# A decoder trunk on one core: both weight rings with slots 4160 bytes apart instead of 4096, and buffers begun at multiples of 1024 bytes

## The chip, the core and the metric

The kernel runs on one core of one Trainium2 chip. The metric is device time in microseconds (us) of one execution, lower is better. The core's engines are TensorE (PE in the profile, its weight loads PEld), VectorE (DVE), ScalarE (ACT), GpSimd (POOL) and SyncE (SP), which here issues most of the DMAs. A time of the kernel is a median of executions; the profile is of one execution.

## What is computed

The reference is two layers of a decoder trunk on 256 tokens of 1024 values, all float32. Cut to what matters:

```python
for l in range(DEPTH):                                   # DEPTH = 2
    h = rms_norm(x, g_mix[l])
    x = x + hybrid_mixer(h, w_in[l], ..., w_out[l])      # short gated convolution beside an mLSTM
    h = rms_norm(x, g_xattn[l])
    x = x + memory_cross_attention(h, rms_norm(mem, g_mem[l]), w_xq[l], w_xk[l], w_xv[l], w_xo[l])
    h = rms_norm(x, g_ffn[l])
    x = x + peer_ffn(h, w_pq[l], sub_keys[l], u_experts[l], v_experts[l])
return rms_norm(x, g_final)
```

peer_ffn picks, for each token and each of 8 heads, 16 of 16384 experts by a product of two sets of 128 keys, and adds `gate * gelu(u_e . h) * v_e` over them. The kernel computes all 16384 experts for all tokens and multiplies by a gate matrix that is zero where an expert wasn't picked.

## The kernel before

**Weights as slabs.** All weights of a layer lie in HBM as 340 slabs of 128 x 1024 float32 (512 KB), in the order of use: 28 for the input projection, 4 memory keys, 8 output, 4 memory keys, 8 queries, 8 memory values, 8 attention output, 16 expert queries, 128 slabs of u (128 experts each) and 128 slabs of v. With two layers these are 680.

**Three rings.** A slab passes through three rings of four slots each (RING = 4), slot j for slabs j, j + 4, and so on. SyncE loads it into raw[j] (load, L341 to L348). ScalarE copies it to w_hi[j] in the type float32r (L537, L592, L699, L710, L778), which rounds it. VectorE subtracts w_hi[j] from raw[j] into w_lo[j], the rest that the rounding lost (lo_part, L833; first_lo, L917). TensorE then multiplies with both halves, so that the product is nearly that of full float32. Semaphores order this: raw_loaded[j], hi_ready, lo_ready[j], and slab_done when TensorE has finished with the slot. ScalarE's copy of the slab four places on waits for slab_done.

**The products.** In the wide product (wide_chunk, L1315 and L1316) a slab is eight blocks of 128 x 128 weights. For each block k two matmuls accumulate in PSUM: w_hi[j, k] as weights against 512 moving columns (the operand's high and low halves, 256 tokens each, act_2[:, :, k, :], two runs of 1 KB that lie 8 KB apart), and w_lo[j, k] against the 256 columns of the high half. The operand is act_2, or pre_2 (the not yet normalised x) or mem_2 (the memory) in other sections. The last four slabs of u go by slab_product (L1309), three matmuls of 256 columns for each block. Here the ring is read as weights.

In the memory values (memory_values, L1587) and in the expert output (expert_out, L1696, its last four slabs L1718) the ring is read the other way: the weights are 128 x 128 blocks of mem_2 or of the gated activations act_2, and half a slot, 512 contiguous columns of w_hi[j] or w_lo[j], is the moving operand. A slab costs twelve such matmuls.

**The order of a layer** is written out by hand for each engine. From the profile's span start, the first layer: mixer to about 140 us, attention to 240, expert queries to 290, then the experts. Between 305 and 490 us the loop `project` (L1357 on) runs over u slabs while VectorE also finds the top 16 of every token (L1099 to L1179); from 500 to 675 us the u products are mixed with 64 groups of fp16 matmuls that build the gate matrix (L1671); from 697 to 1024 us a loop over four v slabs at a time accumulates the output (L1696), with GpSimd multiplying activations by the gate (L509). The second layer follows in the same way, 1026 us later. Other lines named below: the attention scores (L1569), the subtraction and the rounding of a normalised operand (VectorE L907, ScalarE L582, both from xn into act_2, 128 x 1024), and the first slab's products (L1411).

**Where the buffers lie.** All buffers are placed by hand in one arena, one after another in each partition: `sb` (L161) takes the next free byte and rounds the size up to 32; `at` places a name at an offset; `tmp` (L208) places it inside the 128 KB of `gate`, which is only filled late, so that all buffers of the earlier stages (memT, mem_2, pre_2, zT, xn, sq, qT, ...) lie in there.

Of the kernel before, what the change touches and what calls it, by code (L numbers as in the profile page):

```python
# [23 lines left out]
F32R = mybir.dt.float32r  # L24
# [6 lines left out]
ds = bass.ds  # L31

P = 128
D = 1024
KB = D // P
T = 256
TB = T // P
NMEM = 256
# [30 lines left out]
RING = 4  # L69
# [78 lines left out]
def trunk(nc, x, mem, slabs, params, sub_keys, out):  # L148
    ctx = ExitStack()
    with ctx:  # L150
        base = (nc.sbuf_base + 63) // 64 * 64
        limit = nc.sbuf_usable_end
        ctx.enter_context(nc.sbuf_tensor("arena", [P, (limit - base - 64) // 4], FP32))
        top = [base]

        def at(name, offset, shape, dt=FP32):
            return nc.alloc_sbuf_tensor_at(name, shape, dt, offset=offset)

        def sb(name, shape, dt=FP32):
            size = 4  # L160
            for n in shape[1:]:  # L161
                size *= n
            t = at(name, top[0], shape, dt)
            top[0] += (size + 31) // 32 * 32
            assert top[0] <= limit, name
            return t


        raw = sb("raw", [P, RING, D])
        w_hi = sb("w_hi", [P, RING, KB, P], F32R)  # L170
        w_lo = sb("w_lo", [P, RING, KB, P], F32R)
        x_at = top[0]
        xT = sb("xT", [P, KB, T])
        act_at = top[0]
# [26 lines left out]
        pick_at = at("pick_at", top[0], [P, 2, T // 2, 2], FP16)  # L201
        g_parts = at("g_parts", top[0] + 2 * T * 2, [P, T // 2, PARTS, 2], FP16)
        top[0] += (2 + PARTS) * T * 2
        gated_at = top[0]
        gate = sb("gate", [P, NKEYS, T])


        def tmp(name, kib, shape, dt=FP32):  # L208
            size = 2 if dt in (BF16, FP16) else 4
            for n in shape[1:]:  # L210
                size *= n
            assert kib * 1024 + size <= NKEYS * T * 4, name
            return at(name, gated_at + int(kib * 1024), shape, dt)
# [5 lines left out]
        kT = tmp("kT", 8, [P, K_SLABS, NMEM])  # L219
        v_mem = tmp("v_mem", 24, [P, 2, D])  # L220
        zT = tmp("zT", 32, [P, IN_SLABS, T])
# [305 lines left out]
        def _(act):  # L527
            step = Steps(act, act_step)

            def turn(layer, at0, g, j, evac):  # L530

                act.wait_ge(slab_done, layer * SLABS + at0 + g * RING + j + 1)
                if evac is not None:
                    evac(j, g * RING + j).then_inc(half_out, 1)

                act.wait_ge(raw_loaded[j], (layer * (SLABS // RING) + (at0 // RING + 2) + g) * 16)
                nc.scalar.activation(w_hi[:, j].rearrange("p k c -> p (k c)"), raw[:, j, :],  # L537
                                     ACT.Copy).then_inc(hi_ready, 1)
# [13 lines left out]
            def squares(src):  # L552
                nc.scalar.activation(sq[:], src[:], ACT.Square, scale=D ** -0.5).then_inc(sq_ready, 1)

# [5 lines left out]
            def pre_part(k, g_col):  # L560

                nc.scalar.activation(pre_hi[:, k, :], xT[:, k, :], ACT.Copy,
                                     scale=par[:, g_col + k:g_col + k + 1]).then_inc(pre_hi_ready, 1)

            def x_group(layer, at0, ev, pre=None):

                for n in range(KB):
# [3 lines left out]
                    if pre is not None:  # L571
                        pre_part(n, pre)
                    nc.scalar.activation(sq[:, n, :], xT[:, n, :], ACT.Square, scale=D ** -0.5).then_inc(sq_chunk, 1)
                turn(layer, at0 + RING, 0, RING - 1, None)
# [26 lines left out]
            for layer in range(DEPTH):  # L601
# [196 lines left out]
                def of_x(m):  # L798
                    act.wait_ge(x_ffn, layer * X_PARTS + m + 1)
                    for k in (2 * m, 2 * m + 1):  # L800
                        if last:
                            nc.scalar.activation(sq[:, k, :], xT[:, k, :], ACT.Square, scale=D ** -0.5).then_inc(sq_chunk, 1)
                        else:
# [975 lines left out]
```

## Time and profile before

| | us |
|---|---|
| median of 2 runs | 2074.69 |
| lowest and highest run | 2074.56, 2074.82 |
| the profiled execution: its span, first to last instruction | 2075.4 |
| matmuls busy in it (PE) | 2051.7 (99%) |
| VectorE busy | 1644.9 (79%) |
| ScalarE busy | 1192.1 (57%) |
| GpSimd busy | 338.7 (16%) |

For the profiled execution the span is the time that the profile gives; it lies 0.7 us above the median of the runs. A matmul's duration in the profile runs from its start to the modelled end of its pipeline, so durations of neighbours overlap: the pace of TensorE is the time from one start to the next, or a long piece of uninterrupted matmuls divided by their number. PEclk is the granted share of TensorE's full clock of 2.4 GHz; it is 1.00 in all stretches shown here.

### The profile page before, as it was taken

What the parts mean: (1) busy time and instruction counts of PE and PEld (TensorE: products, weight loads), DVE (VectorE), ACT (ScalarE), POOL (GpSimd) and SP (SyncE); (2) the same over time, 40 slices, a digit from 0 to 9 for tenths busy, and PEclk for the clock granted to TensorE, in tenths of its full rate; (3) what the DMA queues carried; (4) which work ended last, traced back from release to release, by engine and by line L of the source; (5) the groups of instructions that cost most, each with busy time, mean ns of one, the idle gap of its engine ahead of it and who ended that gap; (6) DMA issues with size and microseconds to landing.
All of it is one profiled execution on the core that took longest, in us unless ns stands there. A gap on an engine that the chain in (4) does not pass through costs nothing.

```text
span 2075.4 us, 38360 instructions
## 1 busy us (share of the span) xinstructions
PE 2051.7 (99%) x11544; PEld 1757.1 (85%) x11544; DVE 1644.9 (79%) x3041; ACT 1192.1 (57%) x1901; POOL 338.7 (16%) x342
## 2 busy tenths in 40 slices
PE   8999999999999999999999999999999999999998
PEld 6888888888888888888888888888888898888886
DVE  7786769999998676776788858799999986676676
ACT  6555556667666555555565545566666665555553
POOL 4010110000000433333340101000000003333331
PEclk9999999999999999999999999999999999999999
DMA  6455467776566877777653554577666568777773
GB/s 221 146 163 162 162 203 231 235 234 212 192 196 200 282 242 241 241 241 241 208 187 122 185 180 160 197 229 234 217 215 193 196 211 280 242 243 241 241 241 127
DMA packets 174249, 435.54 MB, mean 210 GB/s; under 512 B 19504, under 2 KB 85040, under 8 KB 173136
## 3 DMA queue, kind: packets, MB, share of 16 engines
q1 hardware_dynamic: 173520, 430.06, 63.8%
q0 software_dynamic: 640, 4.32, 0.6%
q8 instruction: 53, 0.87, 0.2%
q14 instruction: 36, 0.29, 0.0%
HBM read 397.60 MB, written 36.70 MB: 209 GB/s over the span
## 4 chain that ended last, share of the span: by engine, by line
PE 93%; DVE 3%; ACT 1%; DMA 1%; issue 1%; SPq 0%; POOL 0%; DVEq 0%; ACTq 0%
PE ps L1315 33%; PE ps L1696 31%; PE ps L1316 17%; PE ps L1671 3%; PE ps L1587 2%; PE ps L1309 2%; DVE w_lo L833 1%; DMA raw<-slabs 1%; PE ps L1718 1%; PE ps L1612 1%; PE ps L1646 1%; PE ps L1569 1%; DMA h_park<-h_out 0%; ACT w_hi L710 0%; PE ps L1485 0%
## 5 line engine op out<-in xcount | busy, mean ns | idle before, releaser
L833 DVE TENSOR_TENSOR w_lo<-raw,w_hi 128x1024 fp32r<-128x1024 f32 x674 | 836.8, 1242 | 274.3 <-ACT w_hi L778 198.2
L1315 PE MATMUL ps<-act,w_hi 128*128 128x512 f32 x2784 | 988.8, 399 | 0.0
L1316 PE MATMUL ps<-act,w_lo 128*128 128x256 f32 x2784 | 778.2, 280 | 0.0
L1315 PEld LDWEIGHTS ps<-act,w_hi 128*128 128x128 f32 x2784 | 522.9, 188 | 120.4 <-issue 3.3
L1696 PE MATMUL ps<-w_hi,act 128*128 128x512 f32 x1936 | 597.2, 390 | 0.6 <-DVE act L1236 0.6
L1316 PEld LDWEIGHTS ps<-act,w_lo 128*128 128x128 f32 x2784 | 525.7, 189 | 0.1
L778 ACT ACTIVATE w_hi<-raw 128x1024 fp32r<-128x1024 f32 x248 | 263.1, 1061 | 321.9 <-PE ps L1696 311.4
L1696 PEld LDWEIGHTS ps<-w_hi,act 128*128 128x128 f32 x1936 | 363.6, 188 | 76.9 <-DVE act L1236 1.4
L1696 PE MATMUL ps<-w_lo,act 128*128 128x512 f32 x968 | 377.1, 390 | 0.0
L509 POOL TENSOR_TENSOR h_in<-h_in,gate 128x256 f32<-128x256 f32 x250 | 235.3, 942 | 446.4 <-DMA h_in<-h_park 446.2
L710 ACT ACTIVATE w_hi<-raw 128x1024 fp32r<-128x1024 f32 x248 | 261.1, 1053 | 0.0
L1696 PEld LDWEIGHTS ps<-w_lo,act 128*128 128x128 f32 x968 | 181.8, 188 | 37.4
L537 ACT ACTIVATE w_hi<-raw 128x1024 fp32r<-128x1024 f32 x168 | 177.2, 1055 | 44.2 <-PE ps L1316 26.1
L1236 DVE TENSOR_TENSOR act<-h_in,act 128x256 fp32r<-128x256 f32 x250 | 186.3, 745 | 6.3 <-ACT act L766 6.3
L716 ACT ACTIVATE h_out<-h_out 128x256 f32<-128x256 f32 x248 | 103.2, 416 | 117.8 <-DVE h_out L1086 116.3
L706 ACT ACTIVATE h_out<-ps 128x256 f32<-128x256 f32 x248 | 94.7, 382 | 131.2 <-PE ps L1316 119.1
L501 POOL DMA_DIRECT2D par<-params x2 | 1.2, 593 | 785.2 <-DVE hot_row L1215 785.2
L1086 DVE TENSOR_TENSOR h_out<-h_out,ps 128x256 f32<-128x256 f32 x248 | 102.3, 412 | 17.1 <-ACT h_out L706 16.9
L766 ACT ACTIVATE act<-h_in 128x256 fp32r<-128x256 f32 x250 | 100.4, 401 | 13.5 <-POOL h_in L509 13.3
L1215 DVE TENSOR_TENSOR hot_row<-row_is,g_parts 128x512 f16<-128x512 f16 x256 | 96.7, 420 | 0.0
L1315 PE MATMUL ps<-pre,w_hi 128*128 128x512 f32 x224 | 79.9, 398 | 0.0
L746 ACT ACTIVATE gate<-ps 128x512 f32<-128x512 f32 x128 | 70.4, 591 | 7.1 <-PE ps L1671 7.1
(261 smaller groups left out, 1830.4 us busy)
## 6 DMA issues: line engine op xcount, KB each, us to landing
raw<-slabs SPq DMA_DIRECT2D x680, 512.0 KB, 4.2
h_park<-h_out SPq DMA_DIRECT2D x256, 128.0 KB, 2.1
h_in<-h_park SPq DMA_DIRECT2D x250, 128.0 KB, 3.9
memT<-mem POOLq DMA_DIRECT2D x2, 1024.0 KB, 6.2
skT<-sub_keys POOLq DMA_DIRECT2D x2, 1024.0 KB, 7.1
x_park<-xT SPq DMA_DIRECT2D x2, 1024.0 KB, 5.7
xT<-x_park SPq DMA_DIRECT2D x2, 1024.0 KB, 7.7
xT<-x SPq DMA_DIRECT2D x4, 256.0 KB, 6.3
```

The costliest lines, as they stand in the source:

```text
L509: nc.gpsimd.tensor_tensor(h[:, n:n + 1, :], h[:, n:n + 1, :], gate[:, ds(g * RING + j, 1), :], ALU.mult).then_inc(gated_ready, 1)
L537: nc.scalar.activation(w_hi[:, j].rearrange("p k c -> p (k c)"), raw[:, j, :], ACT.Copy).then_inc(hi_ready, 1)
L710: nc.scalar.activation(w_hi[:, j].rearrange("p k c -> p (k c)"), raw[:, j, :], ACT.Copy).then_inc(hi_ready, 1)
L716: nc.scalar.activation(slot, slot, ACT.Gelu).then_inc(act_evac, 1)
L766: nc.scalar.activation(hi[:, j:j + 1, :], h[:, j:j + 1, :], ACT.Copy).then_inc(ga_hi_ready, 1)
L778: nc.scalar.activation(w_hi[:, j].rearrange("p k c -> p (k c)"), raw[:, j, :], ACT.Copy).then_inc(hi_ready, 1)
L833: nc.vector.tensor_tensor(w_lo[:, j].rearrange("p k c -> p (k c)"), raw[:, j, :], w_hi[:, j].rearrange("p k c -> p (k c)").bitcast(FP32), ...
L1086: nc.vector.tensor_tensor(slot, slot, ps[:, n % RING:n % RING + 1, 0:T], ALU.add).then_inc(u_sum, 1)
L1236: nc.vector.tensor_tensor(lo[:, j:j + 1, :], h[:, j:j + 1, :], hi[:, j:j + 1, :].bitcast(FP32), ALU.subtract).then_inc(ga_ready, 1)
L1315: nc.tensor.matmul(ps[:, j, :], w_hi[:, j, k, :], a[:, :, k, :], start=(k == 0), stop=False)
L1316: return nc.tensor.matmul(ps[:, j, hi * T:hi * T + T], w_lo[:, j, k, :], a[:, hi, k, :], start=False, stop=(k == KB - 1))
L1696: last = nc.tensor.matmul(ps[:, 2 * b + half, :], a[:, j, b * P:(b + 1) * P], w[:, j, 4 * half:4 * half + 4, :].rearrange("p k c -> p (k c)"),
```

## The change

The arena begins at the next multiple of 1024 bytes instead of 64; a slot of w_hi and of w_lo is 1024 + 16 numbers long, of which the first 1024 are used; and gate begins at a multiple of 1024. The raw ring keeps its 4096 bytes a slot. No instruction is added, removed or moved: on each of the five engines the sequence of instructions, with their shapes and waits, is that of before. What changes is the addresses that they carry.

```diff
+LINE = 1024
+SLOT_GAP = 16
...
-        base = (nc.sbuf_base + 63) // 64 * 64
+        base = (nc.sbuf_base + LINE - 1) // LINE * LINE
...
-        w_hi = sb("w_hi", [P, RING, KB, P], F32R)
-        w_lo = sb("w_lo", [P, RING, KB, P], F32R)
+        w_hi = sb("w_hi", [P, RING, D + SLOT_GAP], F32R)[:, :, 0:D].rearrange("p r (k c) -> p r k c", k=KB)
+        w_lo = sb("w_lo", [P, RING, D + SLOT_GAP], F32R)[:, :, 0:D].rearrange("p r (k c) -> p r k c", k=KB)
...
         top[0] += (2 + PARTS) * T * 2
+        top[0] = (top[0] + LINE - 1) // LINE * LINE
         gated_at = top[0]
```

The free memory of a partition begins at byte 16481, so the start addresses come out as follows (bytes in a partition):

| buffer | before | modulo 1024 | after | modulo 1024 |
|---|---|---|---|---|
| raw, four slots 4096 apart | 16512 | 128 | 17408 | 0 |
| w_hi, slots 0 to 3 | 32896 | 128 each | 33792 | 0, 64, 128, 192 |
| w_lo, slots 0 to 3 | 49280 | 128 each | 50432 | 256, 320, 384, 448 |
| xT, with hot_cols, hot_rows, h_out, early | 65664 | 128 | 67072 | 512 |
| act_2, with h_in and y_nat | 73856 | 128 | 75264 | 512 |
| ident, ones, tri, iota, par and other constants | 90240 on | 640 (ident at 128) on | 91648 on | 384 more (modulo 1024) |
| gate, and all that lies in it (mem_2, pre_2, zT, xn, ...) | 95424 | 192 | 97280 | 0 |

The two rings of 4 x 4160 bytes end at 512 modulo 1024, and so the buffers between them and gate begin there.

## Rows read from the trace of the kernel before

**Rows 1.** The page: its span, and busy time of each engine.
```profile
span 2075.4 us, 38360 instructions
...
PE 2051.7 (99%) x11544; PEld 1757.1 (85%) x11544; DVE 1644.9 (79%) x3041; ACT 1192.1 (57%) x1901; POOL 338.7 (16%) x342
```

**Rows 2.** The chain that ended last: shares of the span by engine and by line.
```profile
PE 93%; DVE 3%; ACT 1%; DMA 1%; issue 1%; SPq 0%; POOL 0%; DVEq 0%; ACTq 0%
PE ps L1315 33%; PE ps L1696 31%; PE ps L1316 17%; PE ps L1671 3%; PE ps L1587 2%; PE ps L1309 2%; DVE w_lo L833 1%; DMA raw<-slabs 1%; PE ps L1718 1%; PE ps L1612 1%; PE ps L1646 1%; PE ps L1569 1%; DMA h_park<-h_out 0%; ACT w_hi L710 0%; PE ps L1485 0%
```

**Rows 3.** The same chain in order of time: start us, us, what.
```profile
188.42 11.21 PE ps L1587 x48
...
624.50 0.94 PE ps L1671 x16
674.00 11.52 PE ps L1309 x96
...
696.75 326.74 PE ps L1696 x1440
...
1213.82 11.19 PE ps L1587 x48
```

**Rows 4.** Stretches, L1315 alone: us, PE (xinstructions), PEld, granted clock, DMA share, GB/s.
```profile
310.00:480.00 170.00, 170.00 (x491) 92.06 (x491) 1.00 0.72 229
1335.00:1505.00 170.00, 170.00 (x482) 90.51 (x482) 1.00 0.70 224
160.00:179.00 19.00, 19.00 (x55) 10.16 (x54) 1.00 0.76 244
1185.00:1204.00 19.00, 19.00 (x56) 10.28 (x55) 1.00 0.76 241
```

**Rows 5.** A stretch, all engines: PE, PEld, DVE, ACT, POOL busy (xinstructions), clock, DMA.
```profile
310.00:480.00 170.00, 170.00 (x982) 148.67 (x982) 160.45 (x516) 109.53 (x187) 0.00 (x0) 1.00 0.72 229
```

**Rows 6.** L833 and L710 by line, expert stretch; L833, output: ns min/median/max.
```profile
L833 DVE TENSOR_TENSOR w_lo<-raw,w_hi x60: 1211/1223/1227, 311.1 to 477.1; 128x1024 fp32r<-128x1024 f32 x60
...
L710 ACT ACTIVATE w_hi<-raw x61: 1050/1052/1056, 310.1 to 479.2; 128x1024 fp32r<-128x1024 f32 x61
...
L833 DVE TENSOR_TENSOR w_lo<-raw,w_hi x119: 1211/1226/1795, 700.1 to 1019.2; 128x1024 fp32r<-128x1024 f32 x119
```

**Rows 7.** Groups by line and shape: xcount | busy us, mean ns | idle before, releaser.
```profile
L1315 PE MATMUL ps<-act,w_hi 128*128 128x512 f32 x2784 | 988.8, 399 | 0.0
L833 DVE TENSOR_TENSOR w_lo<-raw,w_hi 128x1024 fp32r<-128x1024 f32 x674 | 836.8, 1242 | 274.3 <-ACT w_hi L778 198.2 <-ACT w_hi L537 44.9 <-ACT w_hi L710 18.7
...
L1696 PE MATMUL ps<-w_hi,act 128*128 128x512 f32 x1936 | 597.2, 390 | 0.6 <-DVE act L1236 0.6
...
L778 ACT ACTIVATE w_hi<-raw 128x1024 fp32r<-128x1024 f32 x248 | 263.1, 1061 | 321.9 <-PE ps L1696 311.4 <-DMA raw<-slabs 10.4
...
L1696 PE MATMUL ps<-w_lo,act 128*128 128x512 f32 x968 | 377.1, 390 | 0.0
...
L1315 PE MATMUL ps<-pre,w_hi 128*128 128x512 f32 x224 | 79.9, 398 | 0.0
...
L1315 PE MATMUL ps<-mem,w_hi 128*128 128x512 f32 x128 | 46.1, 403 | 0.0
...
L1587 PE MATMUL ps<-w_hi,mem 128*128 128x512 f32 x128 | 41.4, 399 | 0.0
...
L1587 PE MATMUL ps<-w_lo,mem 128*128 128x512 f32 x64 | 25.3, 395 | 0.0
...
L907 DVE TENSOR_TENSOR act<-xn,act 128x1024 fp32r<-128x1024 f32 x16 | 19.2, 1220 | 0.0
...
L582 ACT ACTIVATE act<-xn 128x1024 fp32r<-128x1024 f32 x16 | 16.5, 1056 | 15.9 <-DVE xn L899 15.9
```

**Rows 8.** DMA issues: what, engine, operation, xcount, KB each, median us to landing.
```profile
raw<-slabs SPq DMA_DIRECT2D x680, 512.0 KB, 4.2
```

**Rows 9.** Waits by engine and line: us in total, times, longest us.
```profile
ACT w_hi L778 <- DMA raw<-slabs: 10.4, 4, 3.2
```

## The prediction

> **What bounds the kernel now.** I read the page first for the share of each engine. The profiled execution spans 2075.4 us, 0.7 us above the median of the runs shown (2074.69); all sums below are made against 2075.4. TensorE's matmuls cover 2051.7 us of it [rows 1], so only 23.7 us are left in which it does nothing. The chain that ended last says the same from the other side: 93% of it is PE, and almost all of that is three lines, the two matmuls of the wide products (L1315, L1316) and the expert output (L1696) [rows 2]. The question is therefore at what pace TensorE works, and whether that pace hangs on the addresses that the change moves.
>
> A busy time of pipelined matmuls doesn't give a pace; long uninterrupted pieces of the chain do [rows 3]. 1440 expert-output matmuls of 512 columns take 326.74 us: 226.9 ns each. 96 of the 256-column matmuls of L1309 take 11.52 us: 120.0 ns each. The difference, 106.9 ns for 256 columns, is 2.4 columns per ns, one for each clock at the granted 1.00 (2.4 GHz). So 512 columns cost 213.3 ns, and some 13.4 ns a matmul go to something else; at 256 columns the same 13.3 ns remain. In the wide products I count pairs: a window of 170 us also catches one matmul that began some 0.4 us before it, so 491 of L1315 in the first layer are 170.4 / 491 = 347.0 ns for 512 + 256 columns, which is 320 and 2 x 13.5 [rows 4]. The same code at the same addresses in the second layer has 482: 353.5 ns. So there are two rhythms, 6.5 ns apart for a pair, and the address doesn't choose between them, for it is the same in both layers. It is not one layer's habit either: 19 us of the query slabs hold 55 in the first layer and 56 in the second, the opposite way round, and one pair in 19 us is what 6.5 ns make.
>
> Behind TensorE stands VectorE. In the same stretch of the experts it is busy 160.45 of 170 us, 94%; ScalarE 109.53 [rows 5]. Both share the rings: ScalarE writes w_hi from raw, VectorE writes w_lo from raw and w_hi. Their operations are steady: the rounding on ScalarE 1050 to 1056 ns, the subtraction on VectorE 1211 to 1227 [rows 6]. While GpSimd also works, in the output stage, the slowest subtraction takes 1795 ns, but its median stays at 1226.
>
> **The change part by part.** The instructions stay the same, in the same order, on all five engines, with the same waits; only start addresses move. So no instruction or wait enters the sum, and each price is a change of duration.
>
> The base and the rounding ahead of gate: raw goes from 128 to 0 in its block of 1024 bytes, everything between the rings and gate from 128 to 512 (constants by the same 384), and the gate area from 192 to 0. These moves differ from the ring's own in one way that I can look up in the trace of before: the gate area lies 64 bytes off the rest, modulo 128. There are ready comparisons. VectorE's subtraction from xn, in that area, into act takes 1220 ns (L907) against 1242 for the ring's group, disturbed ones included; ScalarE's copy of the same size 1056 (L582) against 1061 in the output stage (L778) [rows 7] and the 1050 to 1056 above. So for VectorE and ScalarE a shift by 64 bytes costs nothing that these rows show: 0, within about 10 ns x 674 operations, and that would be hidden, as the idle 6% of VectorE in its tightest stretch is 10 us in 170 us, some 160 ns for each of its 60 subtractions. The outer bound is the 1795 ns: if half of the subtractions in both expert stretches took that long (30 x 0.57 = 17 us in 170), VectorE would need 177 in 170, some 7 us more in each layer's stretch. I take 0.
>
> The transfers into raw are 512 KB and land after 4.2 us in the median [rows 8]; ScalarE waited for them only 10.4 us in total, in four places [rows 9]. Source and destination runs stay 4096 bytes long. I take 0; doubling the landing waits would cost at most 10 us.
>
> The 64 bytes between the slots: slots 0 to 3 of w_hi begin at 0, 64, 128 and 192 in their 1024-byte block, w_lo at 256 to 448. TensorE reads them as weights in the wide products and as moving columns in the output stage. Before, both operands lay at multiples of 512 from each other there, and every such distance kept the same pace over 1440 matmuls. What a distance of 64 does, one place shows: the memory values (L1587) stream the same ring slots, but their weights lie in the gate area. 48 of them take 11.21 us in the first layer and 11.19 in the second, 233.3 ns each; the output stage takes 226.9 [rows 3]. That is 6.4 ns more, in both layers. It may be the price of the 64 bytes, or the same two-rhythm effect, caught the same way twice. Bounds for a matmul with a slot at an odd multiple of 64: +6.4 ns above, and below, if the other 13.3 ns have an address in them, down to the 5.4 ns that the fp16 gate matmuls keep (16 of 128 columns in 0.94 us, 58.8 each, of which 53.3 are columns) [rows 3]. I take 0, the row nearest in kind: L1696, whose operands lay at many distances without any effect.
>
> The Trainium skill's page "SBUF — State Buffer", section "Who interferes with whom", says that PE and ACT never wait on anyone at the memory; by that rule L1587 couldn't be slowed by where its weights lie and the sum would be 0 as taken. The 233.3 against 226.9 is what speaks against relying on it.
>
> Sum: 0 on TensorE, 0 on VectorE and ScalarE, 0 on the queues: 2075.4, which is 2074.7 on the scale of the runs; I say 2075.0.
>
> **The rivals.**
>
> Slower, by the ring's own odd slots. The mechanism: TensorE needs one more 6.4 ns step whenever one of its two operands begins 64 bytes off the other modulo 128, as L1587 does. Slots 1 and 3 of both rings are then affected, in half of the work: of 3136 pairs of the wide products [rows 7] 1568, with two matmuls, 3136 x 6.4 = 20 us; of 2904 output matmuls 1452 x 6.4 = 9 us. The gate area comes into line with slots 0 and 2, which gives back at most 192 x 6.4 = 1 us. Full price +28, 2103; if only weights or only columns count, +9 to +20, so I set it at 2094. It decides the sign from the first odd slot whose matmuls start 233 ns apart. For it: the two equal rows in both layers. Against: the wide products change by the same 6.5 ns with no change of address.
>
> A new rhythm. The addresses don't matter, or matter only through the moment at which a stage falls into step, and the stages draw again. Best: the second layer's expert stretch of about 185 us (some 525 pairs) goes to the short rhythm, -3.4, and the shorter sections with it, -7 in all: 2068. Worst: all 3136 pairs run long, +20, less the some 7 us that are lost already: 2088.
>
> Faster: the 13.3 ns are a collision of the two streams that TensorE reads, all of which begin at multiples of 512 from each other, and the shift parts them. With 5.4 left, 7.9 are gained: 2904 x 7.9 = 23 us in the output stage, and 3136 x 15.8 = 50 us in the products, where VectorE, busy 94%, stops it at 6% of 347, 20 ns, so that it isn't the limit yet. Together -73: 2002. Against it: the constant is the same to 0.3 ns for 256 and 512 columns, for one run of columns and for two runs 8 KiB apart, and for all distances in steps of 512. By the Trainium skill's page "TensorE: Matmul & The Clock Gate", section "Wait — 56ns, not 53.3ns?", back-to-back matmuls cost only about 2.5 ns beside their columns; by that figure an estimate of the gain is 2904 x 10.9 + 3136 x 21.7, about 100 us, or 1976; no row of fp32r here shows such a pace.
>
> That the change doesn't do what it says is true in part: only raw and gate begin at multiples of 1024; xT and act begin at 512. It makes no case of its own, since the rows above price both.
>
> **How the numbers follow.** No effect, within 3 us (2072 to 2078): 0.50. New rhythm, 2068 to 2088: 0.24. Odd slots, 2084 to 2103: 0.18. Collision removed, about 2002: 0.08. The range leaves out most of the last case and the upper part of the third: 2066 to 2096. A difference of 2%, 41 us, is about what a measurement of this kernel can tell from no change. Only the collision case goes beyond it on one side: 0.07, as part of it falls short. On the other side stands the odd-slot case at double price, with VectorE's bound on top: 0.03. The rest is 0.90.
>
> **What would show it.** Right: 1440 matmuls of L1696 in 326 to 327 us; pairs of the wide products at 347 or 353 ns, with no difference between even and odd slots; subtraction and rounding at 1.22 and 1.05 us. L1587 tells most: if it falls to 227 while the rest stays, the address mattered only there; if it stays at 233, the address never did. Wrong: odd slots at 233 or more in L1696 and even ones at 227 (slower case); any expert-output pace under 224 (faster case); VectorE's subtraction above 1.3 us with TensorE waiting for w_lo in the expert stretch.

## The result, and the profile after

The changed kernel takes 2090.84 us (median of 2 runs, 2090.69 to 2090.98) against 2074.69 (2074.56 to 2074.82). The ratio is 1.0072 with a 95% interval of [1.0055, 1.0089]: slower by 0.7%, some 16 us. That lies inside the range given (2066 to 2096), but 16 us above the forecast, outside its own 2072 to 2078, and where the odd-slot rival stood (2084 to 2103).

The page of the changed kernel: its span, busy time of each engine, and the shares of the chain that ended last (lines are 3 higher than before: L1318 and L1319 are the wide products, L1699 the expert output).

```profile
span 2089.3 us, 38360 instructions
...
PE 2065.6 (99%) x11544; PEld 1758.6 (84%) x11544; DVE 1675.9 (80%) x3041; ACT 1192.2 (57%) x1901; POOL 371.8 (18%) x342
...
PE 90%; DVE 5%; ACT 2%; DMA 1%; issue 1%; POOL 0%; SPq 0%; ACTq 0%; DVEq 0%
PE ps L1699 32%; PE ps L1318 31%; PE ps L1319 15%; PE ps L1674 3%; DVE w_lo L836 2%; PE ps L1590 2%; PE ps L1312 2%; PE ps L1721 1%; DMA h_park<-h_out 1%; PE ps L1615 1%; PE ps L1649 1%; PE ps L1572 1%; ACT w_hi L713 1%; DMA raw<-slabs 1%; DVE pick L1174 1%
```

Span less busy PE is 2089.3 - 2065.6 = 23.7 us, as it was before, 2075.4 - 2051.7 [rows 1]. TensorE doesn't wait longer for anyone. All of the 13.9 us by which the two profiled spans differ is TensorE at work, at a slower pace. (The other 2 us of the 16 lie between the profiled execution of before and the median of its runs; the last point of the section on the prediction comes to that.)

The same chain in order of time (start us, us, what):

```profile
186.69 11.12 PE ps L1590 x48
...
674.75 11.39 PE ps L1312 x96
...
697.84 333.07 PE ps L1699 x1440
...
1221.38 11.12 PE ps L1590 x48
```

These answer to [rows 3]. The same 1440 matmuls took 326.74 us before and take 333.07 now: 231.3 ns each in place of 226.9. In the second layer it is 343.96 us for 1488, again 231.2. The memory values (L1590) fell a little, from 233.4 to 231.7; the 256-column matmuls (L1312) from 120.0 to 118.6.

Stretches, L1318 alone: us, PE (xinstructions), PEld, granted clock, DMA share, GB/s.

```profile
310.00:480.00 170.00, 170.00 (x488) 91.42 (x487) 1.00 0.71 230
1335.00:1505.00 170.00, 166.56 (x477) 89.41 (x477) 1.00 0.69 228
```

Before, the layers held 491 and 482 [rows 4], one in the short rhythm and one in the long. Now both lie in between: 170.4 / 488 = 349.2 ns a pair, and (166.56 + 0.4) / 477 = 350.0. The mean of the two layers is hardly different from before, 349.6 against 350.2. The clock is granted at 1.00 throughout.

Where the 13.9 us come from, then: 2 x 1488 output matmuls, each 4.4 ns longer, are 13.1 us. Over the pairs of the wide products that another pair follows at once (2888 of the 3136 before, 2886 now) I added up, from the starts in the trace, what each takes above 346.7 ns: 7.5 us before, 9.1 now, which is 1.6 more. The memory values and L1312 give back about 0.7 together. That is 14.0, against 13.9.

VectorE and ScalarE by line (ns min/median/max), the subtraction and the rounding in the expert stretch, then the subtraction in the output stage:

```profile
L836 DVE TENSOR_TENSOR w_lo<-raw,w_hi x61: 1217/1225/1227, 309.0 to 479.4; 128x1024 fp32r<-128x1024 f32 x61
...
L713 ACT ACTIVATE w_hi<-raw x61: 1047/1053/1056, 307.9 to 478.3; 128x1024 fp32r<-128x1024 f32 x61
...
L836 DVE TENSOR_TENSOR w_lo<-raw,w_hi x117: 1210/1226/1599, 699.2 to 1018.2; 128x1024 fp32r<-128x1024 f32 x117
```

Beside [rows 6] the medians agree within 2 ns. The page has VectorE busy 31.0 us longer than before and GpSimd 33.1. Most of that lies in the two products with the gate in the output stage: on GpSimd (L509, now L512) the mean of 250 goes from 942 to 1080 ns, on VectorE (L1236, now L1239) from 745 to 841. TensorE's 23.7 us show that it didn't wait for them. The 512 KB transfers into raw and ScalarE's waits for them are as they were [rows 8, 9]:

```profile
raw<-slabs SPq DMA_DIRECT2D x680, 512.0 KB, 4.0
...
ACT w_hi L781 <- DMA raw<-slabs: 10.2, 4, 3.4
```

**The pace by slot.** A mean over four slots hides what each does. TensorE's timeline around 732 us shows slabs of the output stage in turn (start us, us, what; x2 is the third matmul of one triple and the first of the next, both with w_hi as columns):

```profile
729.60 0.63 PE L1699 MATMUL ps<-w_hi,act 128*128 128x512 f32 x2
730.07 0.39 PE L1699 MATMUL ps<-w_lo,act 128*128 128x512 f32 x1
730.30 0.63 PE L1699 MATMUL ps<-w_hi,act 128*128 128x512 f32 x2
730.77 0.39 PE L1699 MATMUL ps<-w_lo,act 128*128 128x512 f32 x1
731.00 0.62 PE L1699 MATMUL ps<-w_hi,act 128*128 128x512 f32 x2
...
732.39 0.62 PE L1699 MATMUL ps<-w_hi,act 128*128 128x512 f32 x2
732.84 0.39 PE L1699 MATMUL ps<-w_lo,act 128*128 128x512 f32 x1
733.07 0.62 PE L1699 MATMUL ps<-w_hi,act 128*128 128x512 f32 x2
733.52 0.39 PE L1699 MATMUL ps<-w_lo,act 128*128 128x512 f32 x1
733.75 0.62 PE L1699 MATMUL ps<-w_hi,act 128*128 128x512 f32 x2
```

In slot 3 a triple takes 0.70 us (729.60, 730.30, 731.00), 233 ns a matmul. In slot 0, once it has settled, 0.68 (732.39, 733.07, 733.75), 227. In both, the two matmuls of a triple that read w_hi and the one that reads w_lo keep the same pace; in slot 1 a settled triple has 232, 226 and 229. Sorted so over all slabs of a layer, by the order of the matmuls (12 a slab, slots in turn), the starts give, in ns from one matmul to the next:

```
        slot 0                        slot 1         slot 2         slot 3         mean
before  226.8                         226.7          226.7          226.7          226.7
after   228.4                         230.3          232.9          232.9          231.1
after, the twelve matmuls of a slab of slot 0:
        226 236 228 232 231 227 227 227 227 227 227 227
```

Slots 1 to 3 are slow, and slot 0 too for the first five matmuls that follow slot 3, after which it is back at 227. Between the slots only addresses differ. How far the columns (w_hi, w_lo) begin from the weights (act, at 512 modulo 1024) is, by the table of addresses, 0, 64, 128 and 192 bytes modulo 256.

The memory values (L1590) show the same steps. Their weights now lie at 0 modulo 1024, so their columns stand at the same four distances, and by the starts their slots take 229.0, 230.2, 232.9 and 233.1 ns in the first layer and 229.0, 230.3, 232.9 and 233.1 in the second. Before, at one distance for all slots, each slot took 232.8 to 233.6.

### The profile page after: what moved, and what is told of

It is laid out like the page before. It is cut to its first block, busy times and chain, and to the rows that moved or that the text cites. A ratio compares the mean times of both kernels' runs of the same rounds, so it can differ in the third digit from the quotient of the medians.

```text
span 2089.3 us, 38360 instructions
## 1 busy us (share of the span) xinstructions
PE 2065.6 (99%) x11544; PEld 1758.6 (84%) x11544; DVE 1675.9 (80%) x3041; ACT 1192.2 (57%) x1901; POOL 371.8 (18%) x342
## 4 chain that ended last, share of the span: by engine, by line
PE 90%; DVE 5%; ACT 2%; DMA 1%; issue 1%; POOL 0%; SPq 0%; ACTq 0%; DVEq 0%
PE ps L1699 32%; PE ps L1318 31%; PE ps L1319 15%; PE ps L1674 3%; DVE w_lo L836 2%; PE ps L1590 2%; PE ps L1312 2%; PE ps L1721 1%; DMA h_park<-h_out 1%; PE ps L1615 1%; PE ps L1649 1%; PE ps L1572 1%; ACT w_hi L713 1%; DMA raw<-slabs 1%; DVE pick L1174 1%
## 5 line engine op out<-in xcount | busy, mean ns | idle before, releaser
L836 DVE TENSOR_TENSOR w_lo<-raw,w_hi 128x1024 fp32r<-128x1024 f32 x674 | 845.6, 1255 | 255.9 <-ACT w_hi L781 180.3
L1318 PE MATMUL ps<-act,w_hi 128*128 128x512 f32 x2784 | 990.9, 398 | 0.0
L1319 PE MATMUL ps<-act,w_lo 128*128 128x256 f32 x2784 | 780.9, 280 | 0.0
L1318 PEld LDWEIGHTS ps<-act,w_hi 128*128 128x128 f32 x2784 | 522.9, 188 | 119.4 <-issue 3.2
L1699 PE MATMUL ps<-w_hi,act 128*128 128x512 f32 x1936 | 604.6, 393 | 0.6 <-DVE act L1239 0.6
L1319 PEld LDWEIGHTS ps<-act,w_lo 128*128 128x128 f32 x2784 | 523.6, 188 | 0.1
L1699 PEld LDWEIGHTS ps<-w_hi,act 128*128 128x128 f32 x1936 | 363.6, 188 | 85.1 <-DVE act L1239 1.2
L1699 PE MATMUL ps<-w_lo,act 128*128 128x512 f32 x968 | 380.5, 393 | 0.0
L512 POOL TENSOR_TENSOR h_in<-h_in,gate 128x256 f32<-128x256 f32 x250 | 269.8, 1080 | 426.4 <-DMA h_in<-h_park 426.2
L1699 PEld LDWEIGHTS ps<-w_lo,act 128*128 128x128 f32 x968 | 181.6, 188 | 41.8
L1239 DVE TENSOR_TENSOR act<-h_in,act 128x256 fp32r<-128x256 f32 x250 | 210.3, 841 | 6.2 <-ACT act L769 6.2
L1318 PE MATMUL ps<-pre,w_hi 128*128 128x512 f32 x224 | 79.8, 398 | 0.0
```

What stands on the lines that cost most here:

```text
L512: nc.gpsimd.tensor_tensor(h[:, n:n + 1, :], h[:, n:n + 1, :], gate[:, ds(g * RING + j, 1), :], ALU.mult).then_inc(gated_ready, 1)
L836: nc.vector.tensor_tensor(w_lo[:, j].rearrange("p k c -> p (k c)"), raw[:, j, :], w_hi[:, j].rearrange("p k c -> p (k c)").bitcast(FP32), ...
L1239: nc.vector.tensor_tensor(lo[:, j:j + 1, :], h[:, j:j + 1, :], hi[:, j:j + 1, :].bitcast(FP32), ALU.subtract).then_inc(ga_ready, 1)
L1318: nc.tensor.matmul(ps[:, j, :], w_hi[:, j, k, :], a[:, :, k, :], start=(k == 0), stop=False)
L1319: return nc.tensor.matmul(ps[:, j, hi * T:hi * T + T], w_lo[:, j, k, :], a[:, hi, k, :], start=False, stop=(k == KB - 1))
L1699: last = nc.tensor.matmul(ps[:, 2 * b + half, :], a[:, j, b * P:(b + 1) * P], w[:, j, 4 * half:4 * half + 4, :].rearrange("p k c -> p (k c)"),
```

## The experiments

The theory after the result (D in the expectations): the pace of these matmuls hangs on the distance between the start of the columns and the start of the weights, modulo some power of two. Rivals: the spacing of 4160 bytes as such costs (in TensorE, or because four other operations then meet in the memory); the alignment of base and gate to 1024 costs, with the slots innocent; a new rhythm was drawn, and addresses are innocent altogether. Where an expectation has a letter for a rival, S is the spacing and B the alignment. In what follows, "distance" is the start of the columns less the start of the weights, modulo 256, in the output stage; in the wide products, where the ring holds the weights, the same distance stands with the other sign. Each run is compared with runs of the kernel before on the same chip.

### The change in two halves

e1 keeps the alignment and drops the gap, e2 keeps the gap and drops the alignment.

```diff
# e1, from the changed kernel
-SLOT_GAP = 16
+SLOT_GAP = 0
# e2, from the kernel before
+SLOT_GAP = 16
...
-        w_hi = sb("w_hi", [P, RING, KB, P], F32R)
-        w_lo = sb("w_lo", [P, RING, KB, P], F32R)
+        w_hi = sb("w_hi", [P, RING, D + SLOT_GAP], F32R)[:, :, 0:D].rearrange("p r (k c) -> p r k c", k=KB)
+        w_lo = sb("w_lo", [P, RING, D + SLOT_GAP], F32R)[:, :, 0:D].rearrange("p r (k c) -> p r k c", k=KB)
```

> Slots 4096 apart again; raw, both rings, act_2 and the gate area all begin at multiples of 1024. Theory D (the distance modulo 512 between the two streams that TensorE reads, weights and columns, sets its pace): the distance is 0 everywhere, so the output stage returns to 226.7 ns a matmul, the memory values fall from 233.3 to 226.7, and the time is 2074.7 less 1.3, give or take 6 us for the rhythm of the wide products: 2067 to 2080. Rival S (the spacing of the slots, whatever the operand's place): output stage 226.7 too, but the memory values stay at 233.3. Rival B (the alignment of base and gate to 1024 is what costs): the output stage stays at 231 and the time at 2090.

> The slots 4160 bytes apart alone; base and gate as before, so that act_2 stands at 128 modulo 512, the slots of w_hi at 128, 192, 256, 320 and those of w_lo at 384 to 576. Theory D: the distances between ring and act_2 are those of the changed kernel, so the output stage is at 231 ns a matmul and the time at 2088 to 2093. Rival S: the same. Rival B: 226.7 and 2075.

e1: 2071.68 us against 2074.98, ratio 0.9984 [0.9974, 0.9993]. e2: 2091.71, ratio 1.0082 [1.0065, 1.0099]. The chain in order of time of e1, and of e2:

```profile
186.79 10.92 PE ps L1590 x48
...
694.03 326.69 PE ps L1699 x1440
...
1718.91 326.70 PE ps L1699 x1440
```

```profile
187.68 11.11 PE ps L1588 x48
...
698.01 333.07 PE ps L1697 x1440
...
1731.85 333.07 PE ps L1697 x1440
```

The gap alone gives the whole loss, with the changed kernel's 333.07 us to the hundredth. The alignment costs nothing, and brings L1590, whose weights lie in the gate area, from 233.4 ns to 10.92 / 48 = 227.5; under the spacing rival (S) it would have stayed.

### The distance without the gap

e3 leaves the rings as before and moves everything that stands behind them up by 64 bytes, act and the gate area among it: one distance in the output stage, -64, for all four slots of both rings. (The memory values, whose weights lie in the gate area, go from -64 to -128.)

```diff
# e3, from the kernel before
+        top[0] += 64
         x_at = top[0]
```

> The kernel before with one pad of 64 bytes between the rings and xT: slots 4096 apart, but act_2 64 bytes off all of them, the gate area 128 off. Theory D: every output matmul goes to 231 to 234 ns, in all four slots, 13 to 20 us more in that stage; with the wide products between none and 20 us more: 2086 to 2110. Rival S: nothing changes, 226.7 ns and 2075 give or take 4.

2105.22 us, ratio 1.0144 [1.0127, 1.0161]. The chain in order of time, then the stretches of L1316 alone (columns as above):

```profile
690.70 347.45 PE ps L1697 x1488
...
1742.79 336.27 PE ps L1697 x1440
```

```profile
310.00:480.00 170.00, 170.00 (x482) 90.38 (x481) 1.00 0.70 224
1335.00:1505.00 170.00, 166.55 (x472) 88.50 (x471) 1.00 0.68 222
```

The output matmuls take 233.5 ns each (347.45 / 1488), in all four slots alike, and the pairs of both expert stretches 353.5 and 353.7. With slots 4096 apart and nothing aligned otherwise, a distance alone does what the change did, and more of it: the wide products lose too, some 10 us (17.3 us above 346.7 ns a pair, counted as above, in place of 7.5). By the starts a settled slot of the output stage is at 233.3 ns, which is also, to 0.1 ns, what L1587 took before, at the same distance of -64 (its weights at 192, the columns at 128).

Another rival is that TensorE meets VectorE, ScalarE or GpSimd in the memory, whose operands lie in the same buffers. The traces speak against it: 20 output matmuls of e3 run while none of the three is busy, and they take 233.3 ns; 21 such matmuls of the kernel before take 226.7. VectorE's longer busy time goes with the slow output stage and not with the alignment: 1644.9 us before and 1647.5 in e1, but 1671.9 in e2 and 1677.9 in e3. The transfers, which go on nearly all the time, can't be set apart so.

The Trainium skill's page "SBUF — State Buffer", section "Who interferes with whom", has it that PE and ACT never wait on anyone at the memory. Taken as the prediction took it, that leaves an address no price; the runs show one, 226.7 against 233.3 ns, and the measurement decides. They show that TensorE's pace hangs on where its own two operands lie, and not where the time is spent.

### Between the rings, and smaller steps

In the changed kernel w_lo begins 256 bytes off w_hi modulo 1024. e4 puts both at the same place modulo 512, with act. e5, e6 and e7 then vary the distance: slots 16 bytes apart; the same with act 64 higher; slots 64 apart with act 32 higher.

```diff
# e4, from the changed kernel
-LINE = 1024
+LINE = 512
...
         w_hi = sb("w_hi", ...
+        top[0] = (top[0] + LINE - 1) // LINE * LINE
         w_lo = sb("w_lo", ...
+        top[0] = (top[0] + LINE - 1) // LINE * LINE
         x_at = top[0]
# e5, from e4
-SLOT_GAP = 16
+SLOT_GAP = 4
# e6, from e5
+        top[0] += 64
         x_at = top[0]
# e7, from e4
+        top[0] += 32
         x_at = top[0]
```

> Slots 4160 apart, but w_lo begins in the same phase as w_hi, and act_2 and the gate area at 0 modulo 512, so that slot j of both rings is 64 j bytes off its partner. Theory D: slot 0 keeps 226.7 ns in the output stage (but for its first matmul, which follows slot 3), slots 1 to 3 have a pace of their own each, 229 to 234; the time 2085 to 2095. If the ring's two halves must differ for the loss, all slots are at 226.7.

> Slots 16 bytes apart in phase: the columns of an output matmul begin 0, 16, 32 and 48 bytes behind its weights (modulo 256) in slots 0 to 3. If the pace rises smoothly with the distance: 226.7, 227.5, 228.4 and 229.3 ns, the time 2076 to 2080. If only whole steps of 64 bytes count: 226.7 in all four and 2070 to 2073, as with aligned buffers. If the pace has a best distance that isn't 0, a slot is under 226.

> The same with act_2 64 bytes further on: distances -64, -48, -32 and -16 in slots 0 to 3. Smooth from above: 233.3 falling towards 226.7 as the distance nears 0, a mean of about 231, the time 2088 to 2098. Steps of 64: 233.3 in all four, 2100 to 2106. A saw (0 is best, and just below 0 worst): 233.3 to 234 in all four, as at -64.

> Slots 64 apart in phase and act_2 32 further on: distances -32, 32, 96 and 160 in slots 0 to 3. Smooth: 233.4, 228.4, 231.5 and 233 ns; steps of 64: 233.3, 226.7, 230.3 and 232.5, in both a mean of 230.5 to 231.6 and a time of 2086 to 2094. Under either theory no slot is below 226.

e4: 2092.37, ratio 1.0082 [1.0062, 1.0102]. e5: 2090.98, 1.0076 [1.0047, 1.0106]. e6: 2091.51, 1.0079 [1.005, 1.0108]. e7: 2096.21, 1.0102 [1.0072, 1.0131]. Pace of the output stage by slot, from the starts in the traces as above; the distance ahead of each:

```
     slot 0        slot 1        slot 2        slot 3
e4     0 228.4      64 230.3     128 232.9     192 232.9
e5     0 230.4      16 231.4      32 233.8      48 232.7
e6   -64 233.2     -48 234.9     -32 232.4     -16 227.3
e7   -32 233.6      32 233.3      96 234.1     160 233.3
```

e4 repeats the changed kernel slot for slot, so 256 bytes between the rings change nothing. My expectations for the small steps missed: 16 bytes cost as much as 64, and neither a slope nor a step at 64 is in the table. (That e6's time lies in the 2088 to 2098 of the slope is chance, as its slots don't follow it.) Only 0 and -16 settle at 227 (in e6, slot 3 reads 234 for its first matmul and 226 to 227 from then on). Distance 0 itself shows 230.4 in e5 and 228.4 in e4: these are the matmuls that follow a slow slot. Each number is a mean of a slot and so carries what it takes over from the slot ahead: at 64, the later matmuls of the slot repeat 232, 226 and 229 ns (e4 and the changed kernel), a mean of 228.9.

### The period, and the gate area

e8 moves the gate area of the kernel before into line with the rest modulo 256, and nothing else. e9 is e8 with a gap of 256 bytes between the slots.

```diff
# e8, from the kernel before
+        raw_at = top[0]
         raw = sb("raw", ...
...
+        top[0] += (raw_at - top[0]) % 256
         gated_at = top[0]
# e9, from e8: the gap of e2, with
+SLOT_GAP = 64
```

> The kernel before, with the gate area alone moved to the rings' phase modulo 256 (384 modulo 1024 where raw, rings and act_2 stand at 128). If the aligned version's 3 us come from the gate area's 64 bytes: memory values at 227.0 ns, the wide products in the short rhythm in both layers, 2070 to 2073, as there. If the alignment to 1024 itself is needed: the memory values at 227 at most, and 2073 to 2075. If the rhythm is drawn by chance: the memory values' 1.2 us are gained and the long stretch of the second layer may stand in either layer, 2070 to 2078.

> The same with slots of both weight rings 4352 bytes apart, a gap of 256. Theory D with a period of 256: all distances are 0 modulo 256, so output stage 226.7 ns in all slots, memory values 227, and the time of the run beside it within 2 us. Period 512: slots 1 and 3 are slower in the output stage, 229 to 234, 2078 to 2090. Rival S (any spacing but 4096): 231 in all, 2086 to 2092.

e8: 2073.37 us (11 runs) against 2076.05 (21 runs), ratio 0.9988 [0.9979, 0.9997], which doesn't tell the three readings of its expectation apart. e9: 2073.27, ratio 0.999 [0.9981, 0.9999]. The chain in order of time of e9:

```profile
187.65 10.91 PE ps L1590 x48
...
684.00 337.39 PE ps L1699 x1488
...
1719.44 326.71 PE ps L1699 x1440
```

Slots 4352 apart keep 226.7 ns in every slot. So spacing other than 4096 costs nothing as such; the price repeats with 256 bytes, for at 128 (slot 2 of the changed kernel) it is there in full.

### One operand alone

e10 puts only the w_lo ring 64 bytes off, with w_hi, act and gate in line.

```diff
# e10, from e8
+        top[0] += 64
         w_lo = sb("w_lo", [P, RING, KB, P], F32R)
+        top[0] += 192
```

> Slots 4096 apart, act_2 and the gate area in phase with w_hi (modulo 256), and w_lo alone 64 bytes off all of them. If each matmul pays for the distance of its own columns and weights: in the output stage one matmul in three (w_lo) is slower by 4 to 7 ns and the others keep 226.7, a mean of 228 to 229, the wide products' pairs 348 to 350, the time 2077 to 2088. If one distance upsets the rhythm of the matmuls around it too: 231 to 233 in all, and 2086 to 2100.

2087.66 us, ratio 1.0065 [1.0049, 1.0082]. The chain in order of time, then the stretches of L1319 alone:

```profile
683.07 345.22 PE ps L1700 x1488
...
1714.69 345.45 PE ps L1700 x1488
```

```profile
310.00:480.00 170.00, 170.00 (x492) 92.13 (x491) 1.00 0.71 231
1335.00:1505.00 170.00, 169.66 (x490) 91.98 (x490) 1.00 0.70 228
```

One matmul in three has a distance other than 0, and all twelve of a slab take 232.0: an operand out of line slows its neighbours as much as itself (the places of a triple read 231.3, 232.1 and 232.6). In the wide products I expected 348 to 350 ns a pair and got the best, 170.4 / 492 = 346.3 in the first layer and by the starts 346.7 in the expert stretches of both and at most 348 in the other sections. As columns of 512 w_lo costs at this distance; as weights for 256 columns, where the distance has the other sign, it costs nothing.

e11 uses this: each slot of w_lo has 256 bytes more, so that a slab can be written at its start or 64 bytes further on. The v slabs are written and read in line, all others 64 bytes off. e12 is e1 once more, on the same chip as e11.

```diff
# e11, from e8
-        w_lo = sb("w_lo", [P, RING, KB, P], F32R)
+        lo_ring = sb("w_lo", [P, RING, D + 64], F32R)
+        w_lo = lo_ring[:, :, 16:16 + D].rearrange("p r (k c) -> p r k c", k=KB)
+        w_lo_v = lo_ring[:, :, 0:D].rearrange("p r (k c) -> p r k c", k=KB)
...
+                dst = w_lo_v if V_AT <= at0 < SLABS else w_lo
...
-    for i, (w, a) in enumerate(((w_hi, hi), (w_lo, hi), (w_hi, lo))):
+    for i, (w, a) in enumerate(((w_hi, hi), (w_lo_v, hi), (w_hi, lo))):
... (and so in the last four slabs)
```

> All operands in phase modulo 256 for the output stage, but w_lo written and read 64 bytes further on in every slab before it (slots of w_lo 4352 apart, two views of a slot). If the two findings add up: output stage 226.7 ns, wide products at 346.7 ns a pair without a long stretch anywhere, memory values at 232 (their w_lo is off phase), so 2 to 4 us below the aligned version beside it: 2067 to 2071. If the wide products' gain depends on something else than w_lo's place: as the aligned version, within 1 us.

> The aligned version without a gap again, on the same chip as the version with two places: 0.9984 of before, as it was, within 0.001.

e11: 2071.22 us (11 runs, 2070.25 to 2074.34) against 2074.83 (21 runs, 2072.16 to 2076.99), ratio 0.9987 [0.9978, 0.9996]. e12: 2073.70, ratio 0.9996 [0.9987, 1.0005]. The chain in order of time of e11, and its stretches of L1320:

```profile
186.45 11.13 PE ps L1592 x48
...
694.04 326.69 PE ps L1701 x1440
```

```profile
310.00:480.00 170.00, 170.00 (x491) 92.00 (x491) 1.00 0.71 231
1335.00:1505.00 170.00, 170.00 (x492) 92.03 (x491) 1.00 0.70 231
```

e11 has the short pace in both stages, and is the fastest version here by its median, 3.6 us below the kernel before. It is 2.5 us below e12 beside it, within the 2 to 4 expected, though the time itself lies just above the 2067 to 2071. The interval against before ends just short of 1, and e12, which missed its expectation, shows how little that is: the kernel that stood at 0.9984 in e1 stands at 0.9996 now. Of the aligned versions (e1, which is e12, e8, e9, e11) I say that they are no slower, and probably 1 to 4 us faster.

## Why the prediction was right or wrong

**What bounds the kernel: right.** TensorE covers the span less 23.7 us before and after, and a change of its pace reached the end undiminished: 14.0 us found in its stages, 13.9 in the span.

**Base and gate alignment, VectorE, ScalarE, transfers at 0: right.** e1 has them all without the gap and is not slower. Subtraction, rounding, landing and waits stand within 2 ns and 0.2 us of [rows 6, 8, 9]. The longer products with the gate on VectorE and GpSimd, which the prediction didn't price, stayed behind TensorE.

**The 64 bytes between the slots at 0: the step that failed.** The prediction took "the row nearest in kind: L1696, whose operands lay at many distances without any effect". All of those distances were multiples of 512, so that row could show no price for 64. The row of 512 contiguous columns that had another distance was L1587, and its 233.3 ns were the price: e3 gives the same 233.3 to the output stage at the same -64, e1 and e8 take it away from L1587 itself. Its place beside the short and the long rhythm of the wide products made it look like chance. (The wide products from pre and mem also stood 64 off before, 352 pairs in [rows 7]; at 349 to 353 ns a pair, within the two rhythms, they could decide nothing.) Nor did L1587 say what the prediction wanted of it, 227 or 233: it came out at 231.7, a mean over four distances. The measured time lies in the range because the range had been drawn to take in the lower part of a rival, not because this term was right.

**The odd-slot rival: right in kind, wrong in period and in both of its sums.** It named the two operands' distance and L1587 as its witness. But the period is 256, not 128 (e9, and slot 2 at 232.9), and slot 0 pays for its neighbours: the even slots aren't at 227 and the odd ones not all at 233. The output term was set at 9 us (2904 matmuls; with the 72 that read early_hi and early_lo it is 2976) and measures 13.1: means of +1.6, +3.6, +6.2 and +6.2 ns by slot in place of 0, +6.4, 0, +6.4. The term of the wide products was set at 20 us and measures 1.6: their pairs are at 347 to 352 by slot, in both layers, and before one layer stood at 353.5 already. The two errors partly cancel, and that its 2094, chosen between +9 and +28, came near 2090.8 is luck.

**The new rhythm: not needed for the loss, but real.** e2 repeats the loss at 333.07 us in each layer, and no drawing of lots does that. The kernel before, on the other hand, runs between 2072.2 and 2078.5 over all comparisons: there the wide products do fall into one of two rhythms at the same addresses. Nor is it the same each time: e1 and e12 are one kernel, run on two chips, and its query slabs (157 to 181 us, and again in the second layer) ran at 347 ns a pair in both layers of e1 and at 353 to 354 in both layers of e12. The rhythms aren't all of the spread: e11, without the long one in its trace, ranges over 4.1 us too. That "the address doesn't choose between them" holds at a distance of 0 alone: with w_lo 64 bytes off (e10, e11) the short pace held in every section of both layers.

**The collision of the two streams: not borne out.** No distance that was tried goes below 226.7 ns; the 13.4 ns beyond the columns (226.7 less 213.3; the prediction's 226.9 would make them 13.6) remain in every one.

**The scale.** The sum equated the span of 2075.4 with a run of 2075.4. The profiled runs show 1.7 us beside the span (2089.3 in a run of 2090.98, e1 2070.0 in 2071.76), so before's profiled execution was a run of about 2077, some 2 us above its median. That is the part of the 16 us which the two spans don't show.

**What stays open.** Why distance counts modulo 256, why -16 is free and +16 is not, and why w_lo at 64 is free as weights of 256 columns and not as 512 columns: the runs show the pace and not what waits inside. Whether the gain of e8 lies in L1587 (some 1 us) or in the rhythms of the wide products, which stood at 346.7 in both expert stretches of every profiled execution of e1, e8, e9 and e12, is argued from one trace each and not shown.

## What to carry to other kernels

Where fp32r matmuls bound the time, as in this one kernel, begin both operands of each at the same address modulo 256 bytes, ring slots and scratch areas included; spread slots by multiples of 256 if at all. (The weights of 256-column matmuls in the wide products are the exception seen, in e10 and e11.) To judge a change of addresses, look in the trace of before for a row that already has the new relation between operands, even in a small stage, and trust it over a long row that has only the old one. Read the pace from the starts of successive matmuls slot by slot: busy time and the mean of a group (390 ns for L1696, which began one every 227) show neither.

## What the runs showed of the hardware

- The pace of 512-column fp32r matmuls, at a granted clock of 1.00 throughout: 226.7 ns with columns and weights at the same place modulo 256, and also 16 bytes below once settled; slot means of 230 to 235 ns at every other distance tried (-64, -48, -32, 16, 32, 48, 64, 96, 128, 160, 192), 228.9 at 64 once settled. It needs no other engine at work: 233.3 at -64 (e3) and 226.7 at 0 (before) while VectorE, ScalarE and GpSimd are all idle.
- The place itself doesn't count: all at 128 modulo 256 (before) and all at 0 (e1) both give 226.7.
- A matmul out of line slows those around it: 232.0 for all when one in three is out of line (e10), and after a slow slot it takes some matmuls in line until the pace is back: five in the changed kernel (226 236 228 232 231, then 227), ten in e5.
- The pairs of 512 and 256 columns have two rhythms at distance 0, 346.7 and 353.3 ns, and either can hold for a layer's expert stretch (before) or for the query slabs of one kernel in two executions (e1, e12); with both rings 64 off (e3) the expert stretches of both layers are at 353.5, and with only the 256-column matmul 64 off (e10, e11) at 346.7.
